# Layer 0 of a two-layer diffusion step: where GpSimd rotates the next head, and where the spatial statistics begin

### What is the reference?

```python
def mixer_ab(h, w_in, w_s, b_s, q_g, k_g, w_out, pos, ctx_k, ctx_v):
    z = h @ w_in
    u_a, v_a, g_a, q, k, v, g_b = jnp.split(z, idx, axis=-1)
    y_a = chunk_spatial_gate(u_a, v_a, w_s, b_s) * jax.nn.silu(g_a)
    q = rms_norm(q.reshape(b_, t, B_KV_HEADS, B_GROUP, B_HEAD_DIM), q_g)
    k = rms_norm(k.reshape(b_, t, B_KV_HEADS, B_HEAD_DIM), k_g)
    ...
        qr = rope_2d(q, row, col)                                  # latent tokens
        k_all = jnp.concatenate([rope_2d(k, row, col), ctx_k], axis=1)
    y_b = gqa_attend(qr, k_all, v_all).reshape(b_, t, B_WIDTH) * jax.nn.silu(g_b)
    return jnp.concatenate([y_a, y_b], axis=-1) @ w_out, k, v

def chunk_spatial_gate(u, v, w_s, b_s):      # mean and variance of v over 1024 channels
    vn = (v - mu) * lax.rsqrt(var + EPS)
    s = jnp.einsum('gpq,bnqgc->bnpgc', w_s, vn.reshape(b_, n, CHUNK, A_GROUPS, A_GROUP_CH)) + b_s.T[...]
    return u * s
```

### What was edited?

Two places. In GpSimd's program for the heads of layer 0, the rotation of a next head that brings no new keys is preceded by a wait until the running head's 13 steps that free a bank have all been done by VectorE. In VectorE's program, the parts of the spatial norm are dealt out from the step on at which the count of transpositions is 5, not 4.

```diff
                 if r >= 6:
                     next(next_norm, None)
-                if r >= 4 and normed < len(spatial_norms):
+                if r >= 5 and normed < len(spatial_norms):
                     next(spatial_norms[normed], None)
...
                     store_spatial(tiles[0], sp_bufs[0])
                     wait(sp_stored, tiles[0] * 16 + 16)
                     pool.sem_inc(stage_free, 1)
+                if not next_fresh:
+                    wait(S[0].t_free, i * L0.n_bank + (L0.n_bank + 1))
                 rotate_head(L0, i + 1, next_fresh)
                 store_head(L0, i)
                 free_head(L0, i)
```

### Where does the old version spend its time?

The page is one execution under the profiler, slowest core; times in us unless marked ns, Lnnn a source line. Parts: engine busy times, 40 slices in busy tenths (PEclk is TensorE's granted clock), DMA queues, the critical chain, the costliest instruction groups (busy, mean ns, idle before and its releaser), DMA issues.

```text
span 2531.8 us, 36581 instructions
## 1 busy us (share of the span) xinstructions
PE 2414.4 (95%) x11782; PEld 1956.9 (77%) x11782; DVE 1607.5 (63%) x2916; ACT 890.7 (35%) x2012; POOL 355.8 (14%) x411
## 2 busy tenths in 40 slices
PE   5899999999999999999999999999999999999996
PEld 2578888887878778878887778777887888877885
DVE  5456766677776457766356655665666665654876
ACT  3122333232232222223244444544444444432223
POOL 0001111121101010000112212222222222101000
PEclk9999999999999999999999999999999999999998
DMA  9945544453444656644432323332232333347566
GB/s 363 343 162 161 159 153 156 158 166 129 150 153 160 216 191 217 225 145 141 133 103 82 105 89 98 105 103 95 81 109 88 114 100 106 96 159 235 192 203 226
DMA packets 164450, 390.51 MB, mean 154 GB/s; under 512 B 14576, under 2 KB 15216, under 8 KB 159312
## 3 DMA queue, kind: packets, MB, share of 16 engines
q1 hardware_dynamic: 135680, 259.57, 31.3%
q0 software_dynamic: 28624, 129.12, 15.0%
HBM read 328.21 MB, written 62.78 MB: 154 GB/s over the span
## 4 chain that ended last, share of the span: by engine, by line
PE 67%; DVE 14%; ACT 5%; DVEq 5%; issue 4%; DMA 2%; SPq 1%; POOL 0%; ACTq 0%; POOLq 0%
PE ps L645 54%; PE ps L549 3%; PE ps L540 3%; DVE w_lo L1359 3%; PE ps L525 2%; DVE small L1244 2%; DVE ada_sum L1389 1%; ACT w_hi L952 1%; PE ps L661 1%; PE ps L632 1%; DVEq L1466 1%; DVEq L1242 1%; DVE work L1259 1%; DVE wT_lo L1235 1%; ACT q_low_hi L864 1%
## 5 line engine op out<-in xcount | busy, mean ns | idle before, releaser
L645 PE MATMUL ps<-w_hi,hT_hi 128*128 128x512 f32 x2760 | 1123.4, 407 | 13.8 <-issue 7.3
L645 PE MATMUL ps<-w_hi,hT_lo 128*128 128x512 f32 x2760 | 1083.7, 393 | 0.0
L645 PE MATMUL ps<-w_lo,hT_hi 128*128 128x512 f32 x2760 | 1082.1, 392 | 0.0
L645 PEld LDWEIGHTS ps<-w_hi,hT_hi 128*128 128x128 f32 x2760 | 523.1, 190 | 115.5 <-issue 16.5
L645 PEld LDWEIGHTS ps<-w_hi,hT_lo 128*128 128x128 f32 x2760 | 520.6, 189 | 114.9
L1359 DVE TENSOR_TENSOR w_lo<-w_raw,w_hi 128x512 fp32r<-128x512 f32 x544 | 394.9, 727 | 324.9 <-ACT w_hi L952 318.0
L645 PEld LDWEIGHTS ps<-w_lo,hT_hi 128*128 128x128 f32 x2760 | 522.8, 189 | 87.5 <-issue 1.4
L952 ACT CAST w_hi<-w_raw 128x512 fp32r<-128x512 f32 x544 | 335.3, 619 | 443.8 <-PE ps L645 431.7
L1389 DVE SCALAR_TENSOR_TENSOR ada_sum<-w_raw,cond,ada_sum 128x512 f32<-128x512 f32 x480 | 356.4, 784 | 33.5 <-DMA w_raw<-in_w_ada_dram 8.9
L1244 DVE TENSOR_REDUCE small<-ps 128x1 f32<-128x640 f32 (+1 forms) x200 | 143.6, 718 | 62.0 <-PE ps L540 47.4
L878 ACT ACTIVATE work<-ps,small 128x640 f32<-128x640 f32 (+1 forms) x120 | 85.3, 710 | 254.0 <-DVE small L1244 254.0
(11 more groups left out here) (199 smaller groups left out, 2232.9 us busy)
## 6 DMA issues: line engine op xcount, KB each, us to landing
w_raw<-in_w_in_dram SPq DMA_DIRECT2D x208, 512.0 KB, 3.8
w_raw<-in_w_ada_dram SPq DMA_DIRECT2D x256, 256.0 KB, 2.9
z<-stage POOLq DMA_DIRECT2D x27, 1280.0 KB, 5.1
w_raw<-in_w_out_dram SPq DMA_DIRECT2D x64, 512.0 KB, 4.4
work<-z POOLq DMA_DIRECT2D x60, 320.0 KB, 3.8
work<-in_w_ada_dram SPq DMA_DIRECT2D x24, 512.0 KB, 11.7
w_raw<-in_w_ada_dram SPq DMA_DIRECT2D x24, 512.0 KB, 11.4
work<-o POOLq DMA_DIRECT2D x8, 1280.0 KB, 7.1
```

Of the source, the lines that this page charges most:

```text
L645: last = nc.tensor.matmul(ps[:, t, :], x[:, kt, t * P:(t + 1) * P], w[:, kt % RING, :], start=(kt == 0 and i == 0), stop=(kt == KT - 1 and ...
```

### How long did it take before?

| | us |
|---|---|
| median of 3 runs (lowest to highest) | 2535.46 (2532.15 to 2537.57) |
| the profiled execution, its span | 2533.37, 2531.8 |
| busy in the span: TensorE, VectorE, ScalarE, GpSimd | 2414.4, 1607.5, 890.7, 355.8 |
| rotation of a next head begins, heads 0 to 2 running | 318.48, 389.07, 459.67 |
| the same, heads 4 to 6 running | 616.36, 689.73, 762.03 |
| head 4: rotation's last operation ends | 623.04 |
| head 4: VectorE's last copy of the result (L1283), start and length | 617.45, 0.35 |
| first transposition of head 5 | 627.49 |
| TensorE waited for VectorE between 270 and 850 us, L525 (transpositions), for L1235 and for L1283 | 7.5 (10 times), 5.5 (4 times) |

### What happened to the run time?

About level: a run takes 0.34% less time than it did.

Over 16 runs each the kernel before took 2530.33 us (2525.44 to 2539.12) and the changed kernel 2521.94 us (2519.55 to 2527.93): 8.4 us less. The ratio is 0.9966, with a 95% interval of 0.9957 to 0.9975. It is faster, by 0.34%.

What follows compares the result with a forecast made beforehand. The prediction took TensorE to bound layer 0, with only short waits for VectorE to win back. It summed 5.2 + 3 = 8 us, kept 7.5, and forecast 2528.0 us, range 2522 to 2534.

Steps and rivals of the forecast that it cites:

- all of TensorE's wait of 1.72 us before its transposition comes back in heads 0 to 2: End of heads 0 to 2: rotating after the last step removes TensorE's idle time, three times 1.7, 5.2 us won.
- The slack at the next head's first transposition: Heads 0 to 2: rotation ends near 406, next head's first transposition stands at 409.98, leaving some 3.5 us and no new wait.
- nothing is won or lost by the rotation in the heads with spatial work: Rotation moves from 616.36 to about 618, ends near 625, before the transposition at 627.49; nothing won.
- the later statistics win nothing in heads 5 to 7: Spatial norm's statistics in heads 5 to 7: the load was there already, so no gain was counted.
- the later statistics win 3 us in head 4: Head 4: one transposition later the spatial load has landed and the first 0.69 us of statistics is behind: 3 us less.

### Why was the prediction right and wrong?

The direction and the size of the change came out as forecast, 7.5 us less against 8.4 between the medians of 16 runs, but the size did so with luck, since two misses inside it cancelled. The time itself was missed by 0.06 us, 2521.94 us against a range that began at 2522. The step that failed is the starting point. I subtracted from 2535.46 us, the median of three runs, as if it were the kernel's time; over 16 runs the kernel before took 2530.33, 5.1 less, and single runs of it spread from 2525.44 to 2539.12; 35 further runs gave 2532.25. From 2530.33 the forecast change would have led to 2522.8. A range of 12 us around a change of 7.5 us had to hold this spread too.

Main cause of the measured outcome: in heads 0 to 2 GpSimd rotated the next head's queries while VectorE was working toward the copy of the running head's result, VectorE's operations on two operands took up to 2.1 times as long (3.04 against 1.42 us for a pair of accumulations, 1.22 against 0.69 for the split of a weight tile), and TensorE sat idle for 1.7 us per head. With the later rotation alone the kernel took 5.7 us less and these heads became 1.9 us shorter each; with the rotation's operations left out and all else as before, the same three heads became as short. With the later statistics alone the kernel took 3.0 us less.

Point by point:

- That all of TensorE's wait of 1.72 us before its transposition comes back in heads 0 to 2, 5.2 us: it did, and a little more, 5.8 us. The slack at the next head's first transposition was forecast at 3.5 us and measured at 3.5.
- That nothing is won or lost by the rotation in the heads with spatial work: the rotation indeed ended before the next head's first transposition, but I looked only at that one. The later rotation slows VectorE's splits just ahead of the gate's multiplication, which frees the accumulators; it began 0.9 us later, and heads 5 to 7 became 0.9, 0.8 and 0.3 us longer, 2.0 in all. Nor was there nothing to win: with the rotation left out these heads took 2.0 us less than in the kernel before. Leaving it out gave 7.8 us by the medians, delaying it 5.7.
- That the later statistics win nothing in heads 5 to 7, because the load was there already: wrong. VectorE's turn, the split of a transposed block that TensorE waits for, was held not only by the wait for the load, but also by two pieces of statistics of 0.69 us each in front of it. TensorE's waits of 1.00 us in heads 5 and 6 went away with the later statistics alone, and these heads became 1.2 us shorter each, 2.4 in all.
- That the later statistics win 3 us in head 4: the size is not one number. In the profile of before the load was 2.40 us late, TensorE idled for 3.8 us, and its granted clock then stood at 0.51 for 6 us, which cost some 3.0 more; there the statistics alone made the head 6.3 us shorter. In the trace with the later rotation alone, with the same early statistics, the load was 0.64 us late, the wait 2.03 us, the clock 1.00, and the later statistics won 74.64 - 72.78 = 1.9 us. I had taken one execution's wait for the rule and left the clock out. For the statistics alone the small case adds up to 2.4 + 1.9 = 4.3 us and the large one to 2.4 + 6.3 = 8.7; the medians gave 3.0, with an interval of 0.5 to 6.3, which fits the small case only.

The terms as the traces have them, without the lost clock: -5.8 + 2.0 - 2.4 - 1.9 = -8.1 us, beside 8.4 measured (6.3 to 10.9). With the large case of head 4 they are -12.5, outside it. The rotation's share of this is 3.8 us, less than the 5.7 between the medians, but within their interval of 2.0 to 8.4. Two of my misses, +2.0 and -2.4, cancel almost exactly, so a right total did not prove the steps.

That VectorE and GpSimd meet on VectorE's operations with two inputs in SBUF is what the Trainium skill says in "SBUF — State Buffer", section "Who interferes with whom": they share a port pair, and the later one is held until the earlier has finished. The lengthened pairs and splits agree, and so does the copy L1283, which reads its one tile from the accumulators and took 0.61 us for two beside and without the rotation. The runs show that these operations meet, not that it is at that port pair. How the port pair changes hands within a run of operations was not tried.

What stays open is how often the kernel before loses the clock in head 4. Of the four traces with early statistics (the kernel before, and the three in which only the rotation was delayed, the rotation was left out, or TensorE's steps in head 4 were moved) one shows it, the one with the longest wait. The medians do not settle it: moving TensorE's steps in head 4 alone gave 5.7 us (1.8 to 6.8), where 2.2 us would be won against the small case (62.72 - 60.55, up to the gate chunk's first eviction) and 6.6 against the large one (67.13 - 60.55), and both lie in the interval.

### What carries over to other kernels?

An engine off the critical path can still cost time by slowing its neighbour: put its dense work where no result that the critical engine waits for is in the making, and look not only at its own consumer but at the next operation of the neighbour that frees a buffer, here the gate's multiplication. A wait for a load can hide a fixed piece of work in front of a critical operation; such a place has two prices, and only one of them depends on the load. When a forecast is an absolute time, ask first how far the time before is known: the median of three runs was 5 us off that of sixteen, more than half of the change.

### What had not been expected of the hardware

- The same load in head 4, counted from the L741 matmuls of that head to the statistics behind it, was there at 13.8 us in the kernel before, 12.4 with the rotation left out and 12.1 with the later rotation alone, and within 11.5 in the kernel where only TensorE's steps in head 4 were moved.
- A single idle stretch of 3.79 us was followed by some 6 us at a granted clock of 0.51, which nearly doubles its price; idle stretches of 2.0 and 2.4 us at the same place in other traces left the clock at 1.00.
- Much of the difference between the six profiled executions lies ahead of the change. The first group of L741 started between 209.01 and 219.19 us, while the spans lie between 2517.4 and 2531.8, and the granted clock from 60 to 130 us was 1.00 in the earliest (the rotation left out) and 0.91 in the latest (the later rotation alone), as their stretches show:

```profile
60.00:130.00 70.00, 61.50 (x349) 37.88 (x347) 33.92 (x52) 13.06 (x20) 0.00 (x0) 1.00 0.89 327
```

```profile
60.00:130.00 70.00, 60.93 (x320) 37.54 (x317) 34.60 (x52) 12.76 (x20) 0.00 (x0) 0.91 0.90 329
```
